# Query, recurrence-gate and index-query projections in fp32 within the input stage of a hybrid decoder layer

### What is the reference?

```
h = layer_norm(concat([meta, x]))                      # T = 1040 tokens, D = 1024
x_lru, g_lru, q, c_kv, q_idx, k_idx, w_idx, gate_a, gate_b = split(h @ w_in)
xc = causal_conv4(x_lru)                               # 1280 channels, 10 blocks of 128
r, i = sigmoid(blockdiag(xc, w_a)), sigmoid(blockdiag(xc, w_x))
a = exp(-8 * r * softplus(-lam));  s = scan(a, sqrt(1 - a*a) * (i * xc))
y_a = (s * gelu(g_lru)) @ w_branch_a
score = sum_h w_idx[h] * relu(q_idx[h] . k_idx);  keep = causal top_k(score, 256)
q_abs = q @ w_uk;  o = softmax(q_abs . c_kv over keep) @ c_kv @ w_uv
mixed = sigmoid(gate_a) * y_a + sigmoid(gate_b) * (o @ w_branch_b)
x = layer_norm(alpha * h + mixed @ w_out)
x = layer_norm(alpha * x + relu(x @ w_up + b)**2 @ w_down + b)   # 4096 wide
```

### What does the change do?

- The index queries and index weights are multiplied in fp32 from unsplit weights and the unsplit turned own tile.
- The nine units of q and g are loaded in the input stage and multiplied there, one unit per step in steps 2 to 10, into one PSUM bank that ScalarE reads after each group; one Gelu over all 1280 columns follows before the logits.
- The input rows use a ring of five tiles in place of ten; weight slots are rearranged: three early slots, three for the recurrence, own slots for the key weights and the last two gates, six in the region of the turned input.
- The ga projections (split weights, three passes) take the place of q in the last recurrence steps; ScalarE and VectorE split their four units there. The fill of the attention stage begins with ba.
- A selection round has three VectorE instructions (count, compare and scale, double xor on the candidate) where it had five.

```diff
+UNITS += [("q", i, UNIT) for i in range(4)] + [("g", i, UNIT) for i in range(5)]
+FIRST_LRU = len(UNITS)
...
+UNITS += [("ga", i, UNIT) for i in range(4)] + [("uk", 0, UNIT)] + [("ba", i, UNIT) for i in range(5)]
+UNITS += [("gb", i, UNIT) for i in range(4)] + [("uv", 0, UNIT)] + [("bb", i, UNIT) for i in range(4)]
+UNITS += [("wo", i, UNIT) for i in range(4)] + [("up", i, UNIT) for i in range(16)] + [("dn", i, UNIT) for i in range(16)]
...
-    jobs = acc("q0") + acc("q1") + acc("g0") + [("turn", "q", m) for m in range(2)]
+    jobs = acc("ga0") + acc("ga1") + [("turn", "q", m) for m in range(2)]
     jobs += [("turn", "c", m) for m in range(5)]
-    jobs += [("turn", "absorb", m) for m in range(4)] + acc("g1") + [("turn", "g", 0)] + acc("g2")
-    jobs += [("turn", "g", 1)] + [("turn", "g", 2)]
-    fill = acc("ga0") + acc("ga1") + acc("ba") + acc("gb0") + acc("gb1")
+    jobs += [("turn", "absorb", m) for m in range(4)] + [("turn", "g", m) for m in range(3)]
+    fill = acc("ba") + acc("gb0") + acc("gb1")
...
+EARLY_ACCS = ("q0", "q1", "g0", "g1", "g2")
+EARLY_PARTS = [(name, i) for name in EARLY_ACCS for i in range(ACC_UNITS[name][2])]
+EARLY_STEP = 2
+EARLY_READ = {4: 0, 6: 1, 8: 2, 10: 3, 11: 4}
...
+EARLY_SPLITS = {NB: (0, 1), NB + 1: (2,), NB + 2: (3,)}
+KEY_BITS = 31
...
+        def load_input(n):
+            if n >= X_RING:
+                sp.wait_ge(h_turned, n - X_RING + 1)
+            sp.dma_start(xin[n % X_RING][0:ROWS[n], :], sources[n]).then_inc(x_loaded[n], 16)
+
         for n in range(3):
-            sp.dma_start(xin[n][0:ROWS[n], :], sources[n]).then_inc(x_loaded[n], 16)
+            load_input(n)
+        load_unit(UNIT_OF["qidx", 0])
+        load_input(3)
+        load_unit(UNIT_OF["qidx", 1])
+        load_unit(UNIT_OF["kv", 0])
+        load_input(4)
+        load_unit(UNIT_OF["kv", 1])
         sp.dma_start(par[:, :, :], io["lru_params"]).then_inc(par_loaded, 16)
-        load_unit(0)
-        for n in range(3, N_IN):
-            sp.dma_start(xin[n][0:ROWS[n], :], sources[n]).then_inc(x_loaded[n], 16)
-            if n == 4:
-                load_unit(1)
-            if n == 6:
-                load_unit(2)
+        for n, (name, i) in enumerate(EARLY_PARTS):
+            if 1 <= n and n + 4 < N_IN:
+                load_input(n + 4)
+            load_unit(UNIT_OF[name[0], ACC_UNITS[name][1] + i])
...
-        pool.tensor_tensor(hTo_whole, f32(hTo[0]), f32(hTo[1]), ALU.add).then_inc(own_whole, 1)
+        pool.wait_ge(own_high, 1)
+        pool.wait_ge(widx_done, 1)
+        pool.wait_ge(u_used, uses_of(UNIT_OF["g", 4]))
+        pool.tensor_tensor(hTo_low, hTo_whole, f32(hTo_high), ALU.subtract).then_inc(own_split, 1)
...
+        def early_evict(e):
+            name = EARLY_ACCS[e]
+            family, first, parts = ACC_UNITS[name]
+            act.wait_ge(u_used, uses_of(UNIT_OF[family, first + parts - 1]))
+            own, t = (q_own if family == "q" else g_own), int(name[-1])
+            w = min(HALF, (D if family == "q" else D_RNN) - HALF * t)
+            act.activation(own[:, HALF * t:HALF * t + w], ps_early[:, 0:w], ACT.Copy).then_inc(early_read, 1)
...
+        act.activation(g_own, g_own, ACT.Gelu_apprx_tanh).then_inc(g_ready, 1)
...
+            for m in EARLY_SPLITS.get(b, ()):
+                tail_split_high(act, TAIL_SPLIT[m])
...
         def select_bit():
-            dve.tensor_tensor(sel["cand"][:, :], sel["found"][:, :], sel["bit"][:, :], ALU.bitwise_or)
-            dve.drain()
+
+            bit = bits_left.pop()
             dve.tensor_scalar(junk, scores, f32(sel["cand"][:, 0:1]), 0.0, ALU.is_ge, ALU.add,
                               accum_out=sel["count"][:, :])
-            dve.tensor_scalar(sel["bit"][:, :], sel["bit"][:, :], 1, None, ALU.logical_shift_right)
-            dve.drain()
-            dve.tensor_tensor(sel["more"][:, :], sel["count"][:, :], sel["rank"][:, :], ALU.is_ge)
-            dve.drain()
-            dve.copy_predicated(sel["found"][:, :], sel["more"][:, :], sel["cand"][:, :])
+            dve.drain()
+            dve.tensor_scalar(sel["less"][:, :], sel["count"][:, :], sel["rank"][:, 0:1], float(bit), ALU.is_lt, ALU.mult)
+            dve.drain()
+            dve.scalar_tensor_tensor(out=sel["cand"][:, :], in0=sel["cand"][:, :], scalar=bit >> 1, in1=sel["less"][:, :],
+                                     op0=ALU.bitwise_xor, op1=ALU.bitwise_xor)
...
+                tail_split_low(dve, TAIL_SPLIT[m])
...
         def index_queries():
-            pe.wait_ge(h_low, 1)
+            pe.wait_ge(h_high, 1)
             w = IDX_HEADS * IDX_DIM // 2
             for i in range(2):
-                wait_low(pe, UNIT_OF["qidx", i])
+                u = UNIT_OF["qidx", i]
+                wait_loaded(pe, u)
                 for c in range(KC):
-                    last = product(ps_qidx[:, w * i:w * i + w], [hTo[p][:, c, :] for p in range(2)],
-                                   [x[:, w * c:w * c + w] for x in unit("qidx", i)], c == 0, c == KC - 1)
+                    last = pe.matmul(ps_qidx[:, w * i:w * i + w], hTo_whole[:, c, :], raw(u)[:, w * c:w * c + w],
+                                     start=c == 0, stop=c == KC - 1)
                 last.then_inc(u_used, 1)
...
+        def early_part(e):
+            name, i = EARLY_PARTS[e]
+            family, first, parts = ACC_UNITS[name]
+            if i == 0 and name == "q0":
+                pe.wait_ge(qidx_low, 1)
+            elif i == 0:
+                pe.wait_ge(early_read, EARLY_ACCS.index(name))
+            u = UNIT_OF[family, first + i]
+            wait_loaded(pe, u)
+            n, w = (KC // 2, HALF) if parts == 2 else (KC, HALF // 2)
+            for c in range(n):
+                last = pe.matmul(ps_early[:, 0:w], hTo_whole[:, n * i + c, :], raw(u)[:, w * c:w * c + w],
+                                 start=n * i + c == 0, stop=n * i + c == KC - 1)
+            last.then_inc(u_used, 1)
...
+            if EARLY_STEP <= n < EARLY_STEP + len(EARLY_PARTS):
+                early_part(n - EARLY_STEP)
```

More of the change, by code:

```diff
@@ L60 @@
 LEAD = 2
+X_RING = 5
 CHUNKS = NT + 1
@@ L75 @@
 NU = len(UNITS)
 UNIT_OF = {(name, i): u for u, (name, i, _) in enumerate(UNITS)}
[L77 to L83, removed]
+E_SLOTS, H_SLOTS, X_SLOTS = 3, 6, 3
+H_FIRST = E_SLOTS
+X_FIRST = H_FIRST + H_SLOTS
@@ new lines, with slot_of @@
+KV_FIRST = X_FIRST + X_SLOTS
+G_FIRST = KV_FIRST + 2
+SLOTS = G_FIRST + 2
+EARLY_UNITS = [u for u, (name, _, _) in enumerate(UNITS) if name in ("qidx", "q", "g")]
+TAIL_SLOTS = [(len(EARLY_UNITS) + s) % E_SLOTS for s in range(E_SLOTS)] + [H_FIRST + s for s in range(H_SLOTS)]
+def slot_of(u):
+    name, i, _ = UNITS[u]
+    if u in EARLY_UNITS:
+        return EARLY_UNITS.index(u) % E_SLOTS
+    if name == "kv":
+        return KV_FIRST + i
+    if name == "lru":
+        return X_FIRST + i % X_SLOTS if i < NB else G_FIRST + i - NB
+    return TAIL_SLOTS[(u - FIRST_TAIL) % len(TAIL_SLOTS)]
@@ L84 @@
+SLOT = [slot_of(u) for u in range(NU)]
 LRU_SPLIT = KC * P
-IS_SPLIT = [not (name == "lru" and i >= NB) for name, i, _ in UNITS[:FIRST_TAIL]]
-POOL_LOW = [u in (0, 2, 4) for u in range(FIRST_TAIL)]
+HIGH_ROWS = 3
+IS_SPLIT = [name == "kv" or (name == "lru" and i < NB) for name, i, _ in UNITS[:FIRST_TAIL]]
+POOL_LOW = [(name, i) in (("kv", 0), ("lru", 0)) for name, i, _ in UNITS[:FIRST_TAIL]]
 ACC_UNITS = {"q0": ("q", 0, 2), "q1": ("q", 2, 2), "g0": ("g", 0, 2), "g1": ("g", 2, 2), "g2": ("g", 4, 1),
@@ L214, in build_program @@
     top, att_bias, total, inv = (sb(n, [P, NT]) for n in ("top", "att_bias", "total", "inv"))
-    sel = {n: sb("sel_" + n, [P, 1], I32 if n in ("found", "bit", "cand", "neg", "more") else F32)
-           for n in ("count", "rank", "rank_neg", "sign", "thr", "left", "found", "bit", "cand", "neg", "more")}
+    sel = {n: sb("sel_" + n, [P, 1], I32 if n in ("cand", "neg", "less") else F32)
+           for n in ("count", "rank", "rank_neg", "sign", "thr", "left", "cand", "neg", "less")}
     h_own = sb("h_own", [P, D])
@@ L229, in build_program @@
     B = PAD + TP + 1
[L230 to L234, removed]
+    ht = region("ht_region", 2 * KC * TP)
+    work = region("work_region", 9 * B)
+    lru_at = region("lru_region", 4 * KC // 2 * N_KV + KC * P + 2 * P + KC * P)
+    early_at = region("early_region", E_SLOTS * UNIT)
+    gate_at = region("gate_region", 2 * 2 * P)
+    hTo_at = region("hTo_region", 2 * D)
+    q_at = region("q_region", D + D_RNN)
+    hTo_whole, hTo_low, hTo_high = (at_columns(name, hTo_at, first, D, dt).rearrange("p (c n) -> p c n", c=KC)
+                                    for name, first, dt in (("hTo_whole", 0, F32), ("hTo_low", 0, F32R), ("hTo_high", D, F32R)))
+    hTo = [hTo_high, hTo_low]
+    x1, res = at_columns("x1", hTo_at, 0, D), at_columns("res", hTo_at, D, D)
     select_at = region("select_region", T + T // 2)
@@ L237, in build_program @@
     hsel_at = region("hsel_region", NB * P)
[L238 to L251, removed]
```

(118 more changed lines are left out.)

75 lines of the change are left out of this document (31 added, 44 removed).

### What did one profiled run look like?

One profiled execution on the slowest core, in us unless ns is written; L12 is line 12 of the kernel. 1 busy time (PEld: TensorE's weight loads), 2 busy tenths in 40 slices (PEclk: granted clock), 3 DMA queues, 4 the chain that ended last, 5 costly groups with the idle time before them and its releaser, 6 DMA issues.

```text
span 617.6 us, 6494 instructions; the slowest of 8 cores (610.8 to 617.6 us)
## 1 busy us (share of the span) xinstructions
PE 500.6 (81%) x2375; PEld 400.7 (65%) x2375; DVE 439.6 (71%) x629; ACT 316.4 (51%) x374; POOL 16.5 (3%) x16
## 2 busy tenths in 40 slices
PE   0145969778898999998578988999786589999994
PEld 0143969778787888886235666767574357776883
DVE  3899794557899999999889664644046846775885
ACT  0313233353577777668653455444253447775670
POOL 2220000100000000001000000000000000000000
PEclk9997888997999999999799998999897869998998
DMA  8911010210111111035959583643029929998900
GB/s 205 320 66 56 1 36 1 76 44 1 44 44 43 44 44 42 10 118 174 329 160 316 179 298 136 246 163 137 0 67 296 318 67 284 293 332 254 319 19 34
DMA packets 14451, 86.70 MB, mean 140 GB/s; under 512 B 1818, under 2 KB 2074, under 8 KB 5972
## 3 DMA queue, kind: packets, MB, share of 16 engines
q1 hardware_dynamic: 13280, 82.98, 40.8%
q0 software_dynamic: 544, 1.71, 1.2%
q10 hardware_dynamic: 596, 1.59, 0.7%
HBM read 85.76 MB, written 0.52 MB: 140 GB/s over the span
## 4 chain that ended last, share of the span: by engine, by line
PE 35%; DVE 28%; DVEq 7%; ACT 4%; issue 3%; ACTq 0%
PE ps L1154 23%; DVE junk L935 6%; DVE conv L983 5%; DVE hid L996 4%; PE ps L1442 4%; PE ps L1432 2%; PE ps L1358 2%; DVE th L1134 2%; DVE th L994 2%; ACT slot_high L449 2%; PE ps L1287 2%; DVEq L982 2%; DVEq L992 2%; DVE tail_low L453 1%; DVEq L934 1%
## 5 line engine op out<-in xcount | busy, mean ns | idle before, releaser
L453 DVE TENSOR_TENSOR tail_low<-land,slot_high 128x2048 fp32r<-128x2048 f32 x38 | 87.1, 2292 | 47.8 <-ACT slot_high L449 47.6
L449 ACT ACTIVATE slot_high<-land 128x2048 fp32r<-128x2048 f32 x53 | 101.3, 1911 | 37.5 <-PE ps L1154 36.5
L1227 PE MATMUL ps<-hT,slot_high 128*128 128x348 f32 x480 | 93.9, 332 | 13.9 <-ACT conv L750 9.0
L1227 PEld LDWEIGHTS ps<-hT,slot_high 128*128 128x128 f32 x480 | 80.1, 192 | 19.8 <-issue 12.9
L1227 PE MATMUL ps<-hT,slot_low 128*128 128x348 f32 x240 | 51.8, 325 | 0.0
L1154 PE MATMUL ps<-slot_high,hT 128*128 128x320 f32 (+1 forms) x144 | 40.6, 364 | 9.3 <-DVE k_tok L863 5.5
L1272 PE MATMUL ps<-conv,land 128*128 128x348 f32 x120 | 40.3, 474 | 9.1 <-ACT i_gate L757 9.1
L453 DVE TENSOR_TENSOR slot_low<-land,slot_high 128x2048 fp32r<-128x2048 f32 x15 | 34.4, 2293 | 14.5 <-ACT slot_high L449 14.4
L1154 PE MATMUL ps<-slot_high,x1T 128*128 128x512 f32 x128 | 43.9, 415 | 0.0
L1154 PE MATMUL ps<-slot_high,hTo 128*128 128x512 f32 (+2 forms) x112 | 33.5, 372 | 10.8 <-DVE hTo L836 10.8
L935 DVE TENSOR_SCALAR_CACHE_REDUCE junk<-scores,sel_cand 128x1040 bf16<-128x1040 f32 x31 | 40.2, 1296 | 2.8
(11 more groups left out here) (230 smaller groups left out, 917.1 us busy)
## 6 DMA issues: line engine op xcount, KB each, us to landing
land<-in_weights SPq DMA_DIRECT2D x66, 1024.0 KB, 7.5
land<-in_weights SPq DMA_DIRECT2D x8, 640.0 KB, 3.9
xin<-in_x SPq DMA_DIRECT2D x8, 512.0 KB, 19.7
land<-in_weights SPq DMA_DIRECT2D x2, 656.0 KB, 13.0
land<-in_weights SPq DMA_DIRECT2D x2, 512.0 KB, 3.9
cbias<-in_key_pos POOLq DMA_DIRECT2D x1, 520.0 KB, 3.9
xin<-in_x_own SPq DMA_DIRECT2D x1, 512.0 KB, 4.0
gain<-in_ln_in_g POOLq DMA_DIRECT2D x1, 512.0 KB, 9.1
```

Source lines behind the costliest of these rows:

```text
L449: act.activation(tail_parts(u)[0], raw(u), ACT.Copy).then_inc(tail_high, 1)
L453: dve.tensor_tensor(tail_parts(u)[1], raw(u), f32(tail_parts(u)[0]), ALU.subtract).then_inc(tail_lowered, 1)
L1227: last = pe.matmul(ps[:, q, 0:THIRD], w[wa], hT[xb][:, c, THIRD * q:THIRD * q + THIRD], start=c == 0 and n_pass == 0, stop=c == KC - 1 and ...
```

### What were the times without the change?

| what | value |
|---|---|
| measured time, three runs | 628.41 us median (620.26, 645.87, 628.41) |
| the profiled execution's own time; its span on the slowest core | 619.45 us; 617.6 us |
| TensorE busy | 500.6 us (81%) |
| VectorE busy | 439.6 us (71%) |
| ScalarE busy | 316.4 us (51%) |
| selection counts (L935, VectorE), 31 | 40.2 us, 1296 ns each |
| q and g projections (L1308, TensorE), 80 records for 9 units | 34.2 us |
| low parts of tail weights (L453, VectorE), 38 | 87.1 us, 2292 ns each |
| high parts of weights (L449, ScalarE), 53 | 101.3 us, 1911 ns each |

### Faster or slower?

New time over old: 1.0389, so slower.

The change made the kernel slower: 1.0389 times the time of before, 95% interval 1.0364 to 1.0414. In some executions of either kernel the cores of one die ran at a lower clock and took longer; without these the kernel took 643.1 to 645.8 us after the change and 618.8 to 620.9 us before, and the ratio rests on them.

A forecast was written before the change was run, and what follows sets the result against it. The prediction put three of four changed places on the path that sets the end, with VectorE pacing the recurrence. Input stage 5, recurrence 1 and tail -12 sum to -6 us on 619.45 us: 613 us, range 600 to 627.

The forecast's parts named there:

- Start of the input stage: First index product, which waited until 38.81 us for VectorE behind weight splits: tile steps to start about 14 us earlier.
- Body of the input stage: Input stage: nine q and g units add 32 us, TensorE's waits swallow about 13 us, so +19 us.
- The step that failed: Recurrence, VectorE setting the pace: 10 us saved by rounds, +9 us splits, +2 us gate wait; net +1 us.
- (1): Recurrence, selection rounds: one dependent small instruction fewer saves about 0.3 us, 31 rounds 10 us.
- (2): Recurrence, its end: TensorE stands behind the splits with the ga products before the next gate, +2 us.
- (3): Recurrence, its end: four splits of 2.29 us come in on VectorE, +9 us.
- The tail: After the recurrence: first fill about 3 us earlier, four ga units leave (-11 us), about 2 us of waits; net -12 us.
- The adverse case: Half-rate fp32 products in each step and gates behind ga splits: 15 us more, 630 us; slower by over 2%: chance 0.10.

### Why was the prediction wrong?

It forecast 613 us, 6 us less than the profiled 619.45 us, with 10% for slower; measured were about 643.5 us, ratio 1.0389. The main cause: the change put four ga weight units, their splits on VectorE and their products on TensorE, into the last three recurrence steps. With only that placement undone (ga again as fill of the attention stage, the rest of the change kept), the time from the first index logits to the last scan fell from 232.2 to 211.8 us, and cores 4 to 7 took 621.0 to 622.0 us instead of 636.7 to 640.3 us.

Point by point, as sums over the span (+24.2 us, 617.6 to 641.8 us):

- **Start of the input stage: right in kind, 3 us short in size.** Expected were 14 us, as the index products no longer wait for splits. The turn of row tile 2 came 10.9 us earlier (46.6 to 35.7 us).
- **Body of the input stage: right in kind and size.** Expected +19 us from nine fp32 units; measured +20.0 us (71.1 to 91.1 us), TensorE without a gap from 60 to 90 us. A unit of four chunks takes 3.60 us there, so a chunk (128 rows of the weights times 512 columns) 0.90 us. A unit in split operands, twelve products in three passes, takes 2.77 us at the full granted clock, so a chunk 0.69 us: a ratio of 1.30. The Trainium skill, "FP8 and Floating Point Precision", TensorE Precision Notes, counts four passes for true fp32; four against three agrees with it. The first logits came 9.2 us later in sum on the slowest cores, 11.8 us in the medians of the eight, where 5 us had been expected. With 31 of the 40 chunk products left out they came 13.6 us earlier.
- **The step that failed: the recurrence, "+1 us" expected, +18.8 us measured from the first index logits to the last scan.** Three terms were wrong, the second most of all. (1) The gain of the short selection rounds was taken as 31 times 0.3 us, since VectorE was busy 27.95 of 30 us. Each round did get 0.31 us shorter. But a second ring, projection and gate on TensorE, then table load, gate, decay and eviction on ScalarE, is 16.06 us long, and VectorE's step was 15.97 us. The kernel of before with only the short round still had steps of 16.0 us but for one and the last, and took 2.8 us less in this stretch (4.1 us in the medians of the eight cores), not 10. (2) The wait of the gate behind the ga products on TensorE was put at 2 us. In the trace TensorE idled 19.17 us for a low part that VectorE made only behind three selection rounds; then came the 4.3 us of ga, and only then the gate that the scan needs. The distance of the last two scans grew from 17.9 and 19.0 to 26.6 and 26.9 us. With the ga products alone put behind the recurrence, the last scan came 15.4 us earlier and the ratio fell to 1.012 (1.0089 to 1.015); with the products kept, but VectorE's splits ahead of the rounds, this stretch took 8 to 10 us less. The Trainium skill, "PSUM — Partial Sum Buffer", Engine vs sequencer instructions, says that matmuls start and complete in program order; the trace agrees: the gate, next in the program behind twelve ga products, started at 325.28 us, 0.23 us behind the start of the last of them. (3) The four weight splits were sized at 9 us; taking them out of the recurrence as well gave 6.4 us. The stretch also holds the logits stage, for which nothing was added and which grew by about 3.6 us: the last score sum began 19.3 us behind the first logits before and 22.9 us after, with a table load and the Gelu (1.28 and 1.27 us on ScalarE) ahead of the first relu and a slow stretch of TensorE behind it (mean granted clock 0.86 from 126 to 150 us, against 1.00 from 117 to 137 us before).
- **The tail: right in sign, -12 us expected, -3.8 us measured (-5.9 us in the medians of the eight cores).** It was assumed that the mask would keep its distance from the last scan. Three weight splits of 2.29 us went ahead of it in VectorE's order, and it came at 19.5 instead of 12.9 us. With ga back in the fill of the attention stage it came at 12.9 us again. How the rest of the miss divides was not tried.
- **The adverse case** in the prediction named gates waiting behind ga splits together with fp32 products at the half-rate clock in each step. It added 15 us and gave 630 us, though 613 and 15 are 628. The waiting gates were the right mechanism, with too small a weight and size. The half-rate clock did not last through the steps: the mean granted clock was 0.85 from 30 to 60 us (0.89 before) and 0.98 from 60 to 90 us (0.89 before). The chain from VectorE's rounds to the split, from there to ga, to the gate and back to VectorE's scan was not followed through one step.

Some 6 us of the loss remain when ga is back in its place (621 to 622 us on cores 4 to 7, against 612 to 619 us of the kernel before on that chip). They come from the later first logits: in the medians of the eight cores these come at 126.7 instead of 114.9 us, and the stretch to the last scan (211.8 against 213.4 us) and the tail (283.9 against 286.5 us) give back only part of it. How the longer logits stage divides between the Gelu's place and TensorE's clock was not tried.

### What carries over to other kernels?

- In an engine with a fixed order, a filler job that waits for another engine holds up everything behind it. Before putting one into a loop, follow the ring once: who makes its operand, what stands ahead of that in the maker's order, and what waits behind the filler. The q products that stood in the same place before needed only loaded weights and did no harm: with the short rounds the last two steps took 16.0 and 17.8 us both with q there and with nothing there.
- An engine that is busy 93% of a stage need not be the only one that sets its pace. Add up the other rings of a step; the gain of relieving the first ends where the next ring is as long (here 16.06 against 15.97 us).
- Work moved into an earlier stage pays only if that stage has gaps. Here TensorE had 5 us in 30, and nine units with 36.0 us of products in all filled them and lengthened the stage by 20 us.

### What did the runs show of the hardware that was not expected?

- Removing TensorE work did not speed up the input stage in proportion: 25.3 us of products less gave 13.6 us. The mean granted clock of the whole span was 0.907 on that core, against 0.912 after the change; a less busy TensorE was not granted more. From 60 to 90 us it was 0.89 before with TensorE busy for 24.92 us, 0.98 after the change with 30.00 us, and 0.96 with most of the q and g products left out and 24.57 us.
- Right behind idle times of 19.17 and 14.37 us TensorE took 4.3 and 4.7 us for twelve ga products, at a mean granted clock of 0.66 and 0.60. At a granted clock of 1.00 in the tail of the kernel before, twelve such products took 2.77 us. These waits thus cost twice: the wait, and slow products behind it.
